# Attention heads of the second block: the values of one quad in front of the scores of the next

## The chip, the cores and the metric

The kernel runs on one core of one Trainium2 chip. The metric is the device time of one execution in microseconds (us), given as the median of several runs. The difference that a measurement of this kernel can tell from none is a few tenths of a per cent.

## The reference, cut to what matters

The program computes two blocks of two layers each over a sequence of 256 positions with 1024 features. The change touches only the mixing part of the second block, which in each of its two layers computes:

```
z = rms_norm(x) @ w_in                      # q, k, v of both branches, and the gate input zg
o_na = softmax(q k^T + bias_na) @ v         # 8 heads, neighbourhood attention
o_sw = softmax(q k^T + bias_sw, sink) @ v   # 8 heads over 2 key heads, sliding window
g    = sigmoid(zg + b_gate)                 # 2 x 1024 gates
x    = x + (g[0] * (o_na @ w_branch_na) + g[1] * (o_sw @ w_branch_sw)) @ w_out
```

In front of it and behind it stands a gated feed-forward layer. The 16 heads have 64 features each, and each softmax row has 256 scores.

## The kernel before

Every engine runs a list of instructions whose order is written out by hand in Python; there is no planner. The engines meet at semaphores.

**Weights.** All weights come as a stream of slabs through SyncE's queue (three buffers, `raw`). Half a slab is a *unit*. ScalarE rounds a unit to `w_hi` (L383), VectorE computes the rest, `w_lo` (L392), and TensorE uses both, so that float32 accuracy is reached with fast matmuls. The rings of `w_hi` and `w_lo` have four places; each split makes the unit three places ahead of the one in use.

**Heads.** They are worked in four quads of four heads (`pe_quads`, `HEADS2`). Quads 0 and 1 are the neighbourhood heads, quads 2 and 3 the sliding-window heads with a sink. For a quad q:

- `scores(q)` on TensorE (L803): 16 matmuls with 64 contracted rows, into the banks sc0, sc1, acc2, acc3, two heads to a pair.
- `first` on VectorE (L2048): bias and row extreme of each head, two instructions per head (four heads); it needs the pair's `sc_full` or `acc_full`.
- `exps` on ScalarE (L1894 for heads with a sink, L1897): the exponentials and their sums.
- `seconds` on VectorE (L2059 for heads with a sink, L2062, L2065): the sums' reciprocals, and four multiplications for two heads. The third multiplication comes before the second head of the two is ready.
- `turn` on TensorE (L814): four transposes of one head's probabilities into a tp bank; it needs `prob_ready` of that head and the bank. ScalarE copies them out (`copy`, L1904, `prob_t`, `prob_t2b`).
- `values(q)` on TensorE (L830): 16 matmuls with 64 output rows into a tp bank; it needs the four copies.
- `pairs(q)`: ScalarE rounds the result into `act_b` (L1911), and VectorE computes the rest (L2073), which releases the tp bank (`pair_lo`).

The four heads of the next quad use the same `prob` tiles as this quad's.

**Gate tiles.** Between these steps TensorE computes tiles of zg: one unit, eight chunks of two matmuls (L417 and L419 into acc0 or acc1 in turn). For each of them ScalarE splits a unit and copies a half (`gate_part`, L591), and VectorE splits a unit and adds (`gate_sum`, L597). Every second sum is followed by a multiplication on GpSimd (L2174). There are two gate tiles behind `scores(0)` and four in each quad but the last, which has two.

**Late transposes.** In quad 0, three fills of transposed queries and keys (L1795) are still to be made: `turn_late(late[0])` with two fills, `turn_late(late[1])` with one; ScalarE copies them out (`copies`, L1858).

**tp banks.** They are used in turn. `quad_fills` writes down the order of fills, so that every engine finds the same bank numbers and releases.

Behind the quads the branch matmuls begin (L426 to L428).

Of the kernel before, what the change touches and what calls it, by code (L numbers as in the profile page):

```python
# [175 lines left out]
def build(nc, a, out):  # L176
    ctx = ExitStack()
    with ctx:
# [181 lines left out]
        def value(b, name, n):  # L360

            return s[name], b.at(name) + n
# [128 lines left out]
        def next_tp(b, released_by):  # L491
            bank = (b.mark("tp") - 1) % 2
            n, before = b.fill(("tp", bank), released_by)
            return bank, n, before
# [230 lines left out]
        def heads_fill(b):  # L725
            return next_tp(b, (s["heads_t"], b.mark("heads")))
# [38 lines left out]
        def quad_fills(b):  # L765

            plan, late = [], {}
            for q in range(QUADS):
                f = {}
                for i in range(4 * q, 4 * q + 4):  # L770
                    kind, bank = SCORE_BANKS[i % 4]
                    full = sc_full if kind == "sc" else acc_full
                    k, before = b.fill((kind, bank), value(b, "score_seen", i + 1))
                    k = k if kind == "sc" else b.mark(f"acc_full{bank}")
                    f["sc", i] = (sc if kind == "sc" else acc)[bank], full[bank], k, before
                plan.append(f)
            for q in range(QUADS):
                for i in range(4 * q, 4 * q + 4):
                    plan[q]["tp", i] = next_tp(b, value(b, "probT_ready", i + 1))
                if q == 0:  # L780
                    late[0] = [(j, heads_fill(b)) for j in FILLS2[LATE2:LATE2 + 2]]
                pair = b.mark("pair")
                plan[q]["o"] = (*next_tp(b, (s["pair_lo"], pair)), pair)
                if q == 0:
                    late[1] = [(j, heads_fill(b)) for j in FILLS2[LATE2 + 2:]]
            return plan, late

        def pe_quads(pe, b, heads, gate, turn_late):


            fills, late = quad_fills(b)

            def scores(q):
                wait(pe, value(b, "heads_t", 4 if 4 * q < NA else 7))
                for i in range(4 * q, 4 * q + 4):
                    wait(pe, fills[q]["sc", i][3])
                for i in range(4 * q, 4 * q + 4, 2):
                    for t in range(T):
                        for j in (i, i + 1):
                            hd = heads[j]  # L800
                            bank, full, _, _ = fills[q]["sc", j]
                            rows = slice(hd["half"] * HD, (hd["half"] + 1) * HD)
                            mm = nc.tensor.matmul(bank[:, t * S:(t + 1) * S], hT2[rows, hd["q"], t * P:(t + 1) * P],  # L803
                                                  kT2[rows, hd["k"], :], start=True, stop=True)
                            if t == T - 1:
                                mm.then_inc(full, 1)

            def turn(i):
                bank, k, before = fills[i // 4]["tp", i]
                wait(pe, value(b, "prob_ready", i + 1))  # L810
                wait(pe, before)
                for k in range(T):
                    for t in range(T):
                        mm = nc.tensor.transpose(tp[bank][:, (k * T + t) * P:(k * T + t + 1) * P],  # L814
                                                 prob[i % PROBS][:, t * S + k * P:t * S + (k + 1) * P], ident[:, :])
                mm.then_inc(tp_full[bank], 1)

            def values(q):
                bank, _, before, _ = fills[q]["o"]
                wait(pe, value(b, "probT_ready", 4 * q + 4))  # L820
                if q == 0:
                    wait(pe, value(b, "z_act", len(G2)))
                    wait(pe, value(b, "z_dve", len(G2)))
                wait(pe, before)
                for i in range(4 * q, 4 * q + 4, 2):
                    to = tp[bank][:, i // 2 % 2 * S:(i // 2 % 2 + 1) * S]
                    for k in range(T):
                        for j in range(2):
                            v = heads[i + j]["v"]
                            mm = nc.tensor.matmul(to[j * HD:(j + 1) * HD, :], z2[:, k, v:v + HD],  # L830
                                                  probT2[i // 2 % 2][:, (2 * j + k) * S:(2 * j + k + 1) * S],
                                                  start=k == 0, stop=k == T - 1)
                mm.then_inc(tp_full[bank], 1)

            scores(0)
            gate()
            gate()
            for q in range(QUADS):
                last = q == QUADS - 1
                turn(4 * q)  # L840
                turn(4 * q + 1)
                gate()
                turn(4 * q + 2)
                turn(4 * q + 3)
                gate()
                if not last:
                    scores(q + 1)
                if q == 0:
                    turn_late(late[0])
                if not last:  # L850
                    gate()
                values(q)
                if q == 0:
                    turn_late(late[1])
                if not last:
                    gate()
# [818 lines left out]
        FILLS2, LATE2 = (0, 1, 4, 5, 2, 3, 6), 4  # L1675
# [169 lines left out]
        def act_layer2(act, b, l, next_gain):  # L1845
# [15 lines left out]
            for g, (c0, w) in enumerate(G2):  # L1861
# [23 lines left out]
                if g == 0:  # L1885
                    act_bcast(act, b)

            qf, late = quad_fills(b)

            def exps(i):  # L1890
# [16 lines left out]
            def pairs(q):  # L1907
                bank, k, _, _ = qf[q]["o"]
                act.wait_ge(tp_full[bank], k)
                c = HEADS2[4 * q]["chunk"]  # L1910
                nc.scalar.activation(act_b[:, c:c + 2, 0, :], tp[bank][:, :].rearrange("p (c s) -> p c s", s=S),  # L1911
                                     ACT.Copy).then_inc(s["pair_hi"], 1)
# [5 lines left out]
            def gate_part():  # L1918
                act_part(act, b, (b.at("part") + 1) % 2)
# [9 lines left out]
            for q in range(QUADS):  # L1929
                last = q == QUADS - 1  # L1930
                copy(4 * q)
                copy(4 * q + 1)
                split_next()
                gate_part()
                copy(4 * q + 2)
                copy(4 * q + 3)
                split_next()
                gate_part()
                if not last:
                    exps(4 * q + 4)  # L1940
                if q == 0:
                    copies(late[0])
                if not last:
                    exps(4 * q + 5)
                    split_next()
                    gate_part()
                pairs(q)
                if not last:
                    exps(4 * q + 6)
                if q == 0:  # L1950
                    copies(late[1])
                if not last:
                    exps(4 * q + 7)
                    split_next()
                    gate_part()
# [34 lines left out]
        def dve_layer2(dve, b, l, next_gain):  # L1990
# [46 lines left out]
            qf, late = quad_fills(b)  # L2037
# [31 lines left out]
            def pairs(q):  # L2069
                bank, _, _, k = qf[q]["o"]  # L2070
                dve.wait_ge(s["pair_hi"], k)
                c = HEADS2[4 * q]["chunk"]
                nc.vector.tensor_tensor(act_b[:, c:c + 2, 1, :], tp[bank][:, :].rearrange("p (c s) -> p c s", s=S),  # L2073
                                        act_b[:, c:c + 2, 0, :].bitcast(F32), ALU.subtract).then_inc(s["pair_lo"], 1)
# [5 lines left out]
            def gate_sum():  # L2080
                n = b.at("part") - part0
                dve_sum(dve, b, g2[:, n // 2, n % 2, :], (part0 + n + 1) % 2)
# [13 lines left out]
            for q in range(QUADS):  # L2096
                last = q == QUADS - 1
                split_next()
                gate_sum()
                split_next()  # L2100
                gate_sum()
                if not last:
                    for i in range(4 * q + 4, 4 * q + 8):
                        first(i)
                    split_next()
                    gate_sum()
                    seconds(4 * q + 4)
                pairs(q)
                if not last:
                    split_next()  # L2110
                    seconds(4 * q + 6)
                    gate_sum()
# [223 lines left out]
```

## Time and profile before

| | |
|---|---|
| median of 3 runs | 1680.75 us (1680.68 to 1680.98) |
| span of the profiled execution | 1678.3 us (its own time is not recorded; the span runs from its first to its last instruction) |
| TensorE busy | 1657.2 us, 99% of the span |
| VectorE, ScalarE, GpSimd busy | 74%, 59%, 11% |
| heads of the second block, layer 1 and layer 2 | about 839 to 909 us and 1375 to 1445 us |
| HBM | 311.24 MB read, 190 GB/s over the span |

A start and a duration are in us from the first instruction of the span. Matmuls overlap, so the length of a step on TensorE is read from its first start to the first start of the next step, not from durations. An entry in square brackets tells how long the engine was idle before an instruction and what ended it.

### The profile page before, as it was taken

Reading aid. Unit: us, or ns where it says so; the run is one execution under the profiler, and the core shown is the slowest. Engines: PE = TensorE matmul, PEld = TensorE weight load, DVE = VectorE, ACT = ScalarE, POOL = GpSimd, SP = SyncE. Lnnn points to the kernel's source line nnn. Section 1 sums busy time; section 2 is a strip of 40 time slices with the busy share of each in tenths; the row PEclk is TensorE's granted clock in tenths of the full one; section 3 lists DMA queues with packets and bytes.
Section 4 is the critical chain, followed back from the end, with each engine's and each line's share of the span. In section 5 each row is a group of like instructions: output and inputs, shape, how many; then the busy total and the mean of one; then the engine's idle time right before and its main releaser. Section 6 shows DMA issues by size and latency. Waiting matters only on the chain.

```text
span 1678.3 us, 25649 instructions
## 1 busy us (share of the span) xinstructions
PE 1657.2 (99%) x9974; PEld 1449.4 (86%) x9974; DVE 1236.7 (74%) x1982; ACT 989.4 (59%) x1656; POOL 189.3 (11%) x173
## 2 busy tenths in 40 slices
PE   7999999999999999999999999999999999999999
PEld 5788888878888888888888988888888888998888
DVE  7787765778776567876677878767776677778774
ACT  5776654577665455554577665545554467765542
POOL 2620000162100000000521000000000242100000
PEclk9999999999999999999999999999999999999999
DMA  7626555542755555556534555555555643355553
GB/s 283 202 103 212 179 210 196 210 146 102 263 180 210 193 196 188 188 201 248 204 102 147 181 191 185 201 204 193 181 199 200 252 165 127 139 184 192 198 201 126
DMA packets 62014, 313.97 MB, mean 187 GB/s; under 512 B 22681, under 2 KB 24349, under 8 KB 25286
## 3 DMA queue, kind: packets, MB, share of 16 engines
q1 hardware_dynamic: 60374, 303.92, 51.1%
q0 software_dynamic: 1232, 4.22, 0.8%
q10 hardware_dynamic: 288, 4.19, 0.7%
q8 instruction: 80, 1.31, 0.3%
q14 instruction: 40, 0.33, 0.1%
HBM read 311.24 MB, written 7.36 MB: 190 GB/s over the span
## 4 chain that ended last, share of the span: by engine, by line
PE 97%; ACT 2%; DVE 0%; DMA 0%; SPq 0%; issue 0%; DVEq 0%; ACTq 0%
PE acc L417 46%; PE acc L419 23%; PE acc L406 4%; PE acc L408 4%; PE acc L407 4%; PE acc L426 3%; PE acc L427 2%; PE acc L428 2%; PE tp L830 1%; PE tp L814 1%; PE acc L573 1%; ACT work L863 1%; PE sc L803 1%; PE acc L803 0%; PE sc L948 0%; ACT prob L863 0%
## 5 line engine op out<-in xcount | busy, mean ns | idle before, releaser
L392 DVE TENSOR_TENSOR w_lo<-raw,w_hi 128x1024 fp32r<-128x1024 f32 (+1 forms) x564 | 679.9, 1213 | 295.2 <-ACT w_hi L383 293.3
L383 ACT ACTIVATE w_hi<-raw 128x1024 fp32r<-128x1024 f32 (+1 forms) x564 | 583.3, 1039 | 185.6 <-PE acc L419 120.0
L417 PE MATMUL acc<-act_a,w_hi 128*128 128x512 f32 x1440 | 505.8, 395 | 0.0
L417 PE MATMUL acc<-hidden,w_hi 128*128 128x512 f32 x1216 | 421.8, 392 | 0.0
L419 PE MATMUL acc<-act_a,w_lo 128*128 128x256 f32 x1440 | 401.7, 279 | 0.0
L419 PE MATMUL acc<-hidden,w_lo 128*128 128x256 f32 x1216 | 338.9, 279 | 0.0
L417 PEld LDWEIGHTS acc<-act_a,w_hi 128*128 128x128 f32 x1440 | 269.7, 187 | 63.4 <-issue 3.5
L417 PEld LDWEIGHTS acc<-hidden,w_hi 128*128 128x128 f32 x1216 | 227.6, 187 | 51.2
L419 PEld LDWEIGHTS acc<-act_a,w_lo 128*128 128x128 f32 x1440 | 271.5, 189 | 0.1
L591 ACT COPY part<-acc 128x256 f32<-128x256 f32 x272 | 101.3, 373 | 281.0 <-PE acc L419 279.7
L417 PE MATMUL acc<-act_b,w_hi 128*128 128x512 f32 x688 | 239.4, 392 | 0.0
L419 PEld LDWEIGHTS acc<-hidden,w_lo 128*128 128x128 f32 x1216 | 229.2, 188 | 0.0
L419 PE MATMUL acc<-act_b,w_lo 128*128 128x256 f32 x688 | 192.7, 280 | 0.0
L417 PEld LDWEIGHTS acc<-act_b,w_hi 128*128 128x128 f32 x688 | 128.7, 187 | 28.3
L406 PE MATMUL acc<-w_hi,act_a 128*128 128x512 f32 (+2 forms) x352 | 133.5, 379 | 12.6 <-DVE w_lo L392 12.6
L408 PE MATMUL acc<-w_hi,act_a 128*128 128x512 f32 (+2 forms) x352 | 131.1, 372 | 0.0
L407 PE MATMUL acc<-w_lo,act_a 128*128 128x512 f32 (+2 forms) x352 | 130.9, 372 | 0.0
L419 PEld LDWEIGHTS acc<-act_b,w_lo 128*128 128x128 f32 x688 | 130.0, 189 | 0.1
L523 POOL TENSOR_TENSOR rstd<-ms,neg_half 128x2 f32<-128x2 f32 x10 | 10.7, 1065 | 1022.4 <-DVE ms L514 1022.4
L442 ACT ACTIVATE act_a<-x_res,pcol 128x256 fp32r<-128x256 f32 x64 | 31.8, 508 | 101.7 <-DVE x_res L605 92.4
L406 PEld LDWEIGHTS acc<-w_hi,act_a 128*128 128x128 f32 x352 | 66.9, 190 | 25.3 <-issue 14.7
L408 PEld LDWEIGHTS acc<-w_hi,act_a 128*128 128x128 f32 x352 | 66.7, 190 | 11.5
(234 smaller groups left out, 2066.5 us busy)
## 6 DMA issues: line engine op xcount, KB each, us to landing
raw<-in_slabs SPq DMA_DIRECT2D x282, 1024.0 KB, 4.8
na_skew<-in_rpb SPq DMA_DIRECT2D x32, 128.0 KB
na_bias<-na_skew ACTq DMA_DIRECT2D x2, 2048.0 KB, 8.3
t_skew<-t_by_distance POOLq DMA_DIRECT2D x2, 1024.0 KB, 14.1
t_bias<-t_skew POOLq DMA_DIRECT2D x1, 2048.0 KB, 10.3
x_res<-in_x SPq DMA_DIRECT2D x1, 1024.0 KB, 4.9
out_x<-x_res SPq DMA_DIRECT2D x8, 128.0 KB, 5.0
prow<-in_prow SPq DMA_DIRECT2D x1, 518.0 KB
```

Source lines behind the costliest of these rows:

```text
L383: nc.scalar.activation(w_hi[u % RING][:, 0:n], raw[j % RAW][:, (u % 2) * HALF:(u % 2) * HALF + n], ACT.Copy).then_inc(s["unit_hi"], 1)
L392: nc.vector.tensor_tensor(w_lo[u % RING][:, 0:n], raw[j % RAW][:, (u % 2) * HALF:(u % 2) * HALF + n], w_hi[u % RING][:, 0:n].bitcast(F32), ...
L406: nc.tensor.matmul(to, xh, wh, start=first and i == 0, stop=False)
L407: nc.tensor.matmul(to, xh, wl, start=False, stop=False)
L408: mm = nc.tensor.matmul(to, xl, wh, start=False, stop=last and i == n - 1)
L417: nc.tensor.matmul(bank[:, :], wh, src[:, c + i, :, :].rearrange("p i s -> p (i s)"), start=first and i == 0, stop=False, skip_group_check ...
L419: mm = nc.tensor.matmul(bank[:, S:2 * S], wl, src[:, c + i, 0, :], start=False, stop=last and i == n - 1, skip_group_check=True)
L426: nc.tensor.matmul(to, wh, src[:, c, 0, :], start=first, stop=False, skip_group_check=True)
L427: nc.tensor.matmul(to, wh, src[:, c, 1, :], start=False, stop=False, skip_group_check=True)
L428: return nc.tensor.matmul(to, wl, src[:, c, 0, :], start=False, stop=last, skip_group_check=True)
L442: nc.scalar.activation(to[:, n, 0, :], x[:, n, :], ACT.Identity, scale=gain[:, n:n + 1])\
L591: nc.scalar.copy(part[n % 2][:, :], acc[bank][:, 0:S]).then_inc(s["part_ready"], 1)
```

## The change

In each quad but the last, TensorE's order from the second gate tile on was: scores of the next quad, gate tile, values of this quad, gate tile. It becomes: values of this quad, scores of the next quad, gate tile, gate tile. In quad 0 the two late transposes come behind the scores as before, and the third now between the two gate tiles. In `quad_fills` the values' tp bank is taken before the late fills, not between them. ScalarE's and VectorE's `pairs(q)` move to the place in front of the next quad's `exps` and `first`. The last quad's order stays as it is. No instruction is added or removed.

```diff
@@ quad_fills
                     plan[q]["tp", i] = next_tp(b, value(b, "probT_ready", i + 1))
-                if q == 0:
-                    late[0] = [(j, heads_fill(b)) for j in FILLS2[LATE2:LATE2 + 2]]
                 pair = b.mark("pair")
                 plan[q]["o"] = (*next_tp(b, (s["pair_lo"], pair)), pair)
                 if q == 0:
+                    late[0] = [(j, heads_fill(b)) for j in FILLS2[LATE2:LATE2 + 2]]
                     late[1] = [(j, heads_fill(b)) for j in FILLS2[LATE2 + 2:]]
@@ pe_quads
                 turn(4 * q + 3)
                 gate()
+                values(q)
                 if not last:
                     scores(q + 1)
                 if q == 0:
                     turn_late(late[0])
                 if not last:
                     gate()
-                values(q)
                 if q == 0:
                     turn_late(late[1])
@@ act_layer2
                 gate_part()
+                pairs(q)
                 if not last:
                     exps(4 * q + 4)
...
                     split_next()
                     gate_part()
-                pairs(q)
-                if not last:
                     exps(4 * q + 6)
@@ dve_layer2
                 gate_sum()
+                pairs(q)
                 if not last:
                     for i in range(4 * q + 4, 4 * q + 8):
                         first(i)
                     split_next()
                     gate_sum()
                     seconds(4 * q + 4)
-                pairs(q)
-                if not last:
                     split_next()
                     seconds(4 * q + 6)
                     gate_sum()
```

## Rows read from the trace of the kernel before

**Rows 1.** The page, span and engines: busy us, share of the span, instructions.
```profile
span 1678.3 us, 25649 instructions
PE 1657.2 (99%) x9974; PEld 1449.4 (86%) x9974; DVE 1236.7 (74%) x1982; ACT 989.4 (59%) x1656; POOL 189.3 (11%) x173
```

**Rows 2.** Waits, 836 to 915 us: total us, times, longest us.
```profile
DVE w_lo L392 <- ACT w_hi L383: 15.3, 13, 2.2
```

**Rows 3.** Timeline of TensorE, quad 2 into quad 3, layer 1: start, duration, instruction.
```profile
889.49 0.28 PE L419 MATMUL acc<-act_a,w_lo 128*128 128x256 f32 x1
889.70 1.14 PE L803 MATMUL sc<-keys_t,heads_t 64*128 64x256 f32 x8
...
891.63 0.50 PE L417 MATMUL acc<-act_a,w_hi 128*128 128x512 f32 x1
891.97 0.28 PE L419 MATMUL acc<-act_a,w_lo 128*128 128x256 f32 x1
892.08 0.39 PE L417 MATMUL acc<-act_a,w_hi 128*128 128x512 f32 x1
...
894.64 1.08 PE L830 MATMUL tp<-prob_t,z 128*64 128x256 f32 x8
...
896.52 0.50 PE L417 MATMUL acc<-act_a,w_hi 128*128 128x512 f32 x1
...
899.45 1.03 PE L814 MATMUL tp<-ident,work 128*128 128x128 f32 x8
900.24 0.48 PE L417 MATMUL acc<-act_a,w_hi 128*128 128x512 f32 x1
```

**Rows 4.** Timeline of TensorE, the two gate tiles behind the first scores.
```profile
841.17 0.50 PE L417 MATMUL acc<-act_a,w_hi 128*128 128x512 f32 x1
...
846.93 1.03 PE L814 MATMUL tp<-ident,work 128*128 128x128 f32 x8
```

**Rows 5.** Timeline of TensorE's weight loads, first block's heads, layer 1.
```profile
100.05 0.63 PEld L996 LDWEIGHTS acc<-prob_t,z 128*64 128x64 f32 x8 [0.33 <-issue]
103.13 0.63 PEld L996 LDWEIGHTS acc<-prob_t,z 128*64 128x64 f32 x8 [0.17 <-issue]
```

**Rows 6.** Timeline of ScalarE and VectorE, values and pairs of quads 2 and 3.
```profile
896.64 0.60 ACT L1911 ACTIVATE act_b<-tp 128x512 fp32r<-128x512 f32 x1 [1.07 <-PE tp L830]
...
908.84 0.60 ACT L1911 ACTIVATE act_b<-tp 128x512 fp32r<-128x512 f32 x1 [1.51 <-PE tp L830]
...
909.47 0.69 DVE L2073 TENSOR_TENSOR act_b<-tp,act_b 128x512 fp32r<-128x512 f32 x1 [1.69 <-ACT act_b L1911]
```

**Rows 7.** Timeline of VectorE, quad 3's first and seconds, layer 1.
```profile
890.98 0.48 DVE L2048 CUSTOM_DVE_ANT_0 work<-sc,t_bias,neg_sink 128x256 f32<-128x256 f32 x1 [0.34 <-PE sc L803]
...
895.34 1.23 DVE L392 TENSOR_TENSOR w_lo<-raw,w_hi 128x1024 fp32r<-128x1024 f32 x1 [1.04 <-ACT w_hi L383]
...
897.22 1.14 DVE L2065 TENSOR_SCALAR work<-work,rinv 128x256 f32<-128x256 f32 x4
898.28 0.68 DVE L2073 TENSOR_TENSOR act_b<-tp,act_b 128x512 fp32r<-128x512 f32 x1
```

**Rows 8.** Timeline of TensorE and VectorE, the same places for quads 1 and 2.
```profile
862.43 1.14 DVE L2065 TENSOR_SCALAR work<-work,rinv 128x256 f32<-128x256 f32 x4
...
865.12 1.03 PE L814 MATMUL tp<-ident,work 128*128 128x128 f32 x8
...
872.56 1.13 PE L803 MATMUL sc<-keys_t,heads_t 64*128 64x256 f32 x8
...
874.21 0.48 DVE L2048 CUSTOM_DVE_ANT_0 work<-sc,t_bias,neg_sink 128x256 f32<-128x256 f32 x1 [0.71 <-PE sc L803]
...
880.45 1.14 DVE L2065 TENSOR_SCALAR work<-work,rinv 128x256 f32<-128x256 f32 x4
...
882.31 1.03 PE L814 MATMUL tp<-ident,work 128*128 128x128 f32 x8
```

**Rows 9.** Windows of the first block's heads: length, busy us of each engine, granted clock, DMA.
```profile
80.00:90.00 10.00, 8.14 (x57) 6.52 (x57) 7.92 (x36) 9.87 (x31) 2.76 (x2) 1.00 0.30 107
```

## Prediction

> **What bounds the kernel now.** I read the page first. TensorE is busy for 1657.2 us of a span of 1678.3 us [rows 1]; the reader should see that whatever takes TensorE's time here takes the kernel's time, and that work on the other engines is free as long as TensorE never waits for it. The view of waits over the heads of layer 1 came next. It names VectorE and ScalarE as waiting for each other, above all the 13 waits of the split [rows 2], and it holds no wait of TensorE for anybody. So the change can act in two ways only: on TensorE's own costs at the places where it goes from one kind of matmul to another, and by making TensorE wait where it does not now. For the first I read TensorE's timeline as lengths from start to start [rows 3, 4]; for the second the timelines of VectorE and ScalarE from the scores to the next quad's probabilities [rows 6 to 8].
>
> **TensorE's own costs.** In what follows G is a gate tile, S scores, V values, T two heads' transposes. Before, quad 2 runs S 1.93 us (889.70 to 891.63), G 3.01 (to 894.64), V 1.88 (to 896.52), G 2.93 (to 899.45), then T 0.79 (to 900.24): 9.75 us from S to T [rows 3]. After, it is V, S, G, G. The trace has S, G, G, T already, behind the first scores: the two G there take 5.76 us, from 841.17 to 846.93 [rows 4], against 3.01 + 2.93 = 5.94 when each has a narrow step around it. So V 1.88 + S 1.93 + 5.76 = 9.57 us plus x, where x is what it costs to go straight from V to S: a gain of 0.18 − x per quad. The trace never shows V directly in front of S. Bounds: below, nothing, if the two narrow shapes follow each other as equal ones do. Above, 0.2: in the first block the weight load of values idles 0.33 us directly behind scores and 0.17 behind transposes, 0.16 more [rows 5], rounded up. The nearest row for the way into S is the one from G: 889.49 to 889.70 is 0.21, where 891.97 to 892.08 shows 0.11 between the same neighbours inside a tile, so 0.10 [rows 3]. I take x = 0.1. In quad 0 the late transposes stand next to the values already, so only the way from G into V falls away, 0.10 by the same rows; with x it comes out at nothing. Two of the three quads by two layers: 4 × (0.18 − 0.1) = 0.3 us of gain, if nobody waits, and at most 4 × 0.18 + 2 × 0.10 = 0.9 us at x = 0.
>
> The Trainium skill, "TensorEngine Tiling (Array Packing)", section "Tiling Modes", says that a change of the tiling mode, though not one of the tile alone, drains TensorE. Here S has 64 rows and V 64 columns, so each is a mode of its own: by that rule a quad goes from four changes of mode (G-S, S-G, G-V, V-G) to three (G-V, V-S, S-G), which speaks for the change, and V to S is no free step. The trace agrees as far as the 0.10 goes; by the rule alone, six changes fewer would give 6 × 0.10 = 0.6 us of gain.
>
> **The moved scores, and who waits for them.** S now starts V's length and x later behind the second gate tile: 1.88 + 0.1 = 1.98 us. What hangs on it is this chain: `first` on VectorE, `exps` of two heads, a split and `gate_part` on ScalarE, the split and `gate_sum` on VectorE, then `seconds` for the first two heads, for which T waits. In that stretch the order on both engines is the same before and after, because `pairs` stood behind it and stands in front of it now. So the chain keeps its length and moves with its start.
>
> Does `pairs` hold the start up? ScalarE's part starts 2.00 us after V (894.64 to 896.64), VectorE's 0.63 us after that (908.84 to 909.47) [rows 3, 6]; with some 0.61 us until VectorE is free again (0.69 less the overlap of 0.08 that its four multiplications show between 897.22 + 1.14 and 898.28 [rows 7]) VectorE is free 3.24 us after V's start. `first` can begin 1.28 us after S (889.70 to 890.98) [rows 3, 7], that is 1.98 + 1.28 = 3.26 us after V's start. The two meet; `pairs` costs nothing where it now stands, and is 0.08 us late only at x = 0. The cover is TensorE's V and S themselves.
>
> How much slack had the chain? The four multiplications end at 897.22 + 1.14 = 898.36 for the second head; T starts at 899.45 and needs that head halfway, at 899.45 + 0.79 / 2 = 899.85 [rows 3, 7]. From the multiplication's end to TensorE's start I allow 0.1 us, an estimate: about one step of 0.11 us from matmul to matmul [rows 3]. Slack: 1.39 us. Shift: 1.98. So T's second half comes 0.59 us later than before. Its first half is ready 0.53 us earlier than the second (two of four multiplications over 1.06 us, 897.22 to 898.28) and would wait about as long.
>
> The same sum for quad 1 into quad 2: the multiplications end at 880.45 + 1.14 = 881.59, T needs them at 882.31 + 0.40 = 882.71, slack 1.02. But there `first` came 1.65 us after S (872.56 to 874.21) and not 1.28 [rows 8]; if it comes after 1.28 now, the shift is 1.98 − 0.37 = 1.61, and T is 0.59 us late again. If the 0.37 comes back, it is 0.96. For quad 0 into quad 1 the heads have no sink and the slack is wider: 865.12 + 0.40 − (862.43 + 1.14) − 0.1 = 1.85 us [rows 8], so T is 0.13 us late. There ScalarE's `copies` stand in the chain: they need the late transposes, which end some 1.9 us later too, as everything else in the chain does. The second late fill now waits for `pair_lo`, 3.24 us after V, while TensorE gets to it only 1.88 + 0.1 + 1.93 + 0.4 = 4.3 us after V: covered by S and the first fill. The gate sums, the weight ring and the banks stay covered: the unit for each gate tile is split three tiles ahead. `seconds` for the other two heads ends two to three us later relative to T's start but is wanted a whole gate tile after it, and since T itself is late it fits.
>
> TensorE has nothing else to do while it waits, since it takes its instructions in order: the G behind T is queued behind it, and everything after. Late is late: no later idle time absorbs it. SyncE's queue waits for VectorE's splits, which move by at most some 2 us, with three slab buffers ahead of use; no gain or loss from transfers.
>
> **Sum.** Per layer 0.13 + 0.59 + 0.59 = 1.31 us, in which TensorE's own gain is swallowed, because the chain and not TensorE then sets T. Twice that is 2.6 us. The sum is made on the profiled execution, whose span of 1678.3 us lies 2.45 us under the median of the runs; the difference lies around the span and is not touched. 1680.75 + 2.6 = 1683.4 us, 0.16% more.
>
> **Rivals.**
> - *The likeliest*: TensorE waits in front of or inside T at the three quads; 1683.4 us, chance 0.68.
> - *The chain keeps up* and only the changes of shape count: this needs `first` to start or the splits to run more than half a us earlier than I read. 1680.75 − 0.3 = 1680.4 us; 1680.15 if six changes of shape at 0.10 are saved outright, 1679.9 at x = 0. For it speaks that nothing on TensorE waits now; against it that 1.98 exceeds each slack. Chance 0.12. The rule of "TensorEngine Tiling (Array Packing)" in the Trainium skill, "Tiling Modes", is on this side.
> - *The other side, slower than the bound of 0.2%*: the chain itself becomes longer, by VectorE instructions that stretch or start late as the one 0.37 us late in quad 1 did [rows 8]. At each of six places, 6 × 0.37 = 2.2 us more: 1685.6 us. It decides from 0.8 us in all (3.4 − 2.6), that is from two or three such delays. Against it: the late start shows at one place and not in quad 3 [rows 7]. Chance 0.18, with the upper end of x in it (6 × 0.1 = 0.6 us more).
> - *The clock*: a wait of half a us could lower the granted clock. In the first block TensorE was busy only 8.14 of 10 us and the granted clock stayed 1.00, the level of 2.4 GHz [rows 9]. Chance 0.02; a us or two at the level of 1.2 GHz per quad would cost as much again, some 1689 us.
>
> **How the numbers follow.** A measurement of this kernel can tell about 0.2% from no change, 3.4 us here. The likeliest case's own range is 1682.2 (waits of 0.35 instead of 0.59) to 1684.6 (waits of 0.9, or x at 0.2 and one late start). Reaching towards the others until no more than 0.2 is left out gives 1681.0 to 1685.0. Slower by over 0.2% means over 1684.1: the third and fourth rival and little of the first, 0.20. Faster by over 0.2% has no mechanism, since the largest gain is 0.9 us: 0.02 for what I do not see. Within 0.2%: 0.78.
>
> **What would show it.** In the profile after, the waits should list TensorE's transposes (L814) as waiting for VectorE's multiplications (L2065), six times, 2 to 3 us in all; the two multiplications' ends should lie some 1.6 to 2 us later behind the second gate tile; V to S should be 1.9 to 2.1 us, and G, G, T 5.76. L2073 should start about 2.6 us after V, and L2048 right behind it. If TensorE shows no wait at L814, the prediction is wrong by its main term. If S starts over 0.2 us later than V's 1.88, x is wrong. If the sum is right at these places and the time is not, the difference was made elsewhere, in the late fills or the gate sums.

## The result, and the profile after

The changed kernel takes 1683.17 us (median of 17 runs, 1682.48 to 1684.26) against 1680.55 us before (17 runs, 1680.12 to 1681.52) measured beside it: a ratio of 1.0015 with a 95% interval of 1.0008 to 1.0022. It is slower by 2.6 us, clear of the noise, and still within the bound of 0.2%. The forecast was 1683.4 us.

The page of the changed kernel, span and engines. The span grew by 2.8 us, and TensorE's busy time by 1.0 of them [rows 1]; this is the first sign that it now stands still.

```profile
span 1681.1 us, 25649 instructions
PE 1658.2 (99%) x9974; PEld 1448.2 (86%) x9974; DVE 1236.4 (74%) x1982; ACT 988.8 (59%) x1656; POOL 189.3 (11%) x173
```

The waits of the changed kernel in the heads of layer 1 (who waited for whom, us in total, times, longest) have two lines that the view of before did not have. Layer 2 has the same two (with 0.8 as the longest in the first).

```profile
PEld tp L813 <- DVE work L2063: 1.7, 3, 0.7
...
PE tp L813 <- DVE work L2063: 0.8, 2, 0.4
```

L813 and L2063 are L814 and L2065 of the kernel before; the diff shifts the numbers. TensorE's transposes wait for VectorE's multiplications, in each of the three quads. The line of the weight loads (PEld) is the better one to read: a matmul row counts idle time only from the modelled end of the matmul before, so it misses quad 0 and, in quad 1, shows 0.42 us where the weight loads show 0.75. The start-to-start lengths below give what was really lost.

TensorE's timeline of the changed kernel, quad 1 into quad 2, layer 1:

```profile
872.96 1.08 PE L829 MATMUL tp<-prob_t,z 128*64 128x256 f32 x8
...
874.84 1.14 PE L802 MATMUL sc<-keys_t,heads_t 64*128 64x256 f32 x8
...
883.10 1.18 PE L813 MATMUL tp<-ident,work 128*128 128x128 f32 x8 [0.42 <-DVE work L2063]
884.03 0.47 PE L417 MATMUL acc<-act_a,w_hi 128*128 128x512 f32 x1
...
886.89 1.04 PE L813 MATMUL tp<-ident,work 128*128 128x128 f32 x8
...
890.63 1.08 PE L829 MATMUL tp<-prob_t,z 128*64 128x256 f32 x8
```

From the first narrow step to the transposes' end it is 884.03 − 872.96 = 11.07 us, where quad 2 before had 900.24 − 889.70 = 10.54 [rows 3]: 0.53 more. The two gate tiles behind the scores take 6.34 us (876.76 to 883.10) where they take 5.76 with nobody waiting [rows 4]: 0.58 of late start. The transposes themselves take 0.93 us instead of 0.79, because the second head is waited for as well: its multiplications end at 882.43 + 1.14 = 883.57 on VectorE, in the middle of them. Of this loss, 0.19 is paid for by TensorE's own gain, which vs_seconds_first below shows alone.

The chain of waits tells where it comes from. This is a stretch of the changed kernel's chain that ended last (start, length, what); before, such a stretch held nothing but TensorE.

```profile
873.03 1.90 PE tp L829 x16
874.93 0.02 issue
874.95 0.61 ACT act_b L1910
875.56 0.02 issue
875.59 0.44 DVE act_b L2071
876.03 0.17 issue
876.19 0.14 DVE work L2046
...
878.58 0.99 ACT work L1896 x4
879.57 0.96 ACT w_hi L383
880.53 0.02 issue
880.55 1.23 DVE w_lo L392
881.77 0.34 DVE branch_gates L597
882.11 0.08 DVE tot L2057
882.19 0.02 issue
882.21 0.19 DVE rinv L2060
882.40 0.02 issue
882.43 0.63 DVE work L2063 x2
883.05 0.04 issue
883.10 1.18 PE tp L813 x8
```

The reader should see three things in it. VectorE's `first` (L2046) starts right behind `pairs` (L2071). The exponentials of the first two heads are done at 879.57. And then 2.5 us go by with a weight split on ScalarE, one on VectorE and a gate sum, none of which the transposes need, before the sums are turned into reciprocals.

To add it up I use one length per layer, *the stage*: from the first step behind quad 0's second gate tile to the start of the last values. In it nothing but the change differs.

| | layer 1 | layer 2 | both, against before |
|---|---|---|---|
| before | 906.85 − 854.45 = 52.40 | 1442.79 − 1390.40 = 52.39 | |
| after | 908.35 − 854.79 = 53.56 | 1445.51 − 1391.99 = 53.52 | +2.29 |

By place, from the narrow step to the transposes' end: quad 0 goes from 11.46 to 11.53 (+0.07), quads 1 and 2 from 10.54 to 11.07 and 11.08 (+0.53 and +0.54). The rest of the span's 2.8 us lies outside the heads, above all 0.34 in front of them. That is no effect of the change: the code in front of the heads is the same in all ten kernels of this document, and in their profiled executions the first scores of layer 1 begin anywhere between 839.21 and 841.02 us.

### The profile page after: what moved, and what is told of

The parts are those of the page before. It is cut to its first block, busy times and chain, and to the rows that moved or that the text cites. A ratio compares the mean times of both kernels' runs of the same rounds, so it can differ in the third digit from the quotient of the medians.

```text
span 1681.1 us, 25649 instructions
## 1 busy us (share of the span) xinstructions
PE 1658.2 (99%) x9974; PEld 1448.2 (86%) x9974; DVE 1236.4 (74%) x1982; ACT 988.8 (59%) x1656; POOL 189.3 (11%) x173
## 4 chain that ended last, share of the span: by engine, by line
PE 95%; ACT 3%; DVE 1%; issue 0%; DMA 0%; SPq 0%; DVEq 0%; ACTq 0%
PE acc L417 45%; PE acc L419 23%; PE acc L406 4%; PE acc L408 4%; PE acc L407 4%; PE acc L426 3%; PE acc L427 2%; PE acc L428 2%; PE tp L813 1%; PE tp L829 1%; PE acc L573 1%; ACT work L862 1%; ACT w_hi L383 1%; DVE w_lo L392 0%; ACT work L1896 0%; PE sc L947 0%
## 5 line engine op out<-in xcount | busy, mean ns | idle before, releaser
L591 ACT COPY part<-acc 128x256 f32<-128x256 f32 x272 | 101.3, 372 | 282.1 <-PE acc L419 280.7
```

What stands on the lines that cost most here:

```text
L591: nc.scalar.copy(part[n % 2][:, :], acc[bank][:, 0:S]).then_inc(s["part_ready"], 1)
```

## The experiments

Each kernel was timed in 5 rounds beside the kernel before on the same chip. The 95% intervals of the ratios reach about 0.0009 (1.5 us) to either side, so that the smaller effects are read from the stage, in one profiled execution each. It tells about 0.1 us apart: the one gate tile between quad 1's two groups of transposes takes 2.85 to 2.91 us in kernels in which nothing waits there. Theory 1 says: the scores start one values' length later, the chain behind them keeps its length, and TensorE waits for its end. Its rival, theory 2, says: the order itself costs (late transposes, tp banks, `pairs` in front of `first`). The stage of every run is in a table behind the last experiment. All kernels compute the whole reference.

**vs_seconds_first: take the detour out of the chain.** In the changed kernel, `seconds` goes in front of the split and the gate sum:

```diff
                         first(i)
+                    seconds(4 * q + 4)
                     split_next()
                     gate_sum()
-                    seconds(4 * q + 4)
-                    split_next()
                     seconds(4 * q + 6)
+                    split_next()
                     gate_sum()
```

> The changed kernel, with VectorE's normalisation of the next quad's probabilities (seconds, both pairs of heads) moved in front of the weight split and the gate sum it stood behind. Theory 1 (the chain first, exponentials, split, gate sum, seconds starts 1.95 us later than before and TensorE's transposes wait for it): in the changed kernel's trace the multiplications end at 883.57 us although the exponentials of those two heads end at 879.47; without split and sum in between they end about 881.1, TensorE's transposes would be due at 882.5 and the wait is gone. What is left is TensorE's own gain from fewer changes of shape, 4 x 0.18 + 2 x 0.17 = 1.1 us: 1679.5 us, from values to the transposes' end 10.36 us instead of 11.07 in quads 1 and 2. At most 0.2 us of wait at the next pair of heads. Theory 2 (the order itself costs: late transposes, tp banks, pairs in front of first): the time stays at 1683.2 us.

Measured: 1679.65 us against 1680.96, ratio 0.9993 (0.9984 to 1.0002). The stage is 1.19 us shorter than before in both layers together, and 3.48 shorter than in the changed kernel. The waits hold no line of TensorE for VectorE. VectorE's and TensorE's timelines of this kernel:

```profile
880.59 1.14 DVE L2063 TENSOR_SCALAR work<-work,rinv 128x256 f32<-128x256 f32 x4
...
883.09 1.04 PE L813 MATMUL tp<-ident,work 128*128 128x128 f32 x8
883.88 0.48 PE L417 MATMUL acc<-act_a,w_hi 128*128 128x512 f32 x1
```

The values began at 873.53 in this run, so the transposes start 9.56 us behind them and end at 10.35, and the probabilities are ready 1.4 us ahead. The order of the tp banks, the late fills and `pairs` are those of the changed kernel, and so is TensorE's whole order; theory 2 falls.

**before_seconds_first: the control.** The same move in the kernel before:

```diff
                         first(i)
+                    seconds(4 * q + 4)
                     split_next()
                     gate_sum()
-                    seconds(4 * q + 4)
                 pairs(q)
                 if not last:
-                    split_next()
                     seconds(4 * q + 6)
+                    split_next()
                     gate_sum()
```

> The kernel before with the same move of seconds in front of split and gate sum: the control. Theory 1: TensorE waited for nothing there, so nothing changes, 1680.5 us within 0.5. A rival by which earlier splits or normalisations help or hurt anywhere (weight ring, VectorE's load) would move it by as much as it moves the changed kernel, about 3.5 us.

Measured: 1680.8 us against 1680.96, ratio 0.9999 (0.999 to 1.0007), the stage 0.04 us longer. The move is worth nothing where the chain has slack. So it helps the changed kernel only by removing the wait.

**vs_sum_behind: a smaller dose.** In the changed kernel only the gate sum goes behind `seconds`:

```diff
                     split_next()
-                    gate_sum()
                     seconds(4 * q + 4)
+                    gate_sum()
                     split_next()
```

> The changed kernel with only the gate sum (0.34 us) moved behind seconds of the first two heads: a smaller dose of the same. Theory 1: the probabilities are ready 0.34 us earlier, the delay of quads 1 and 2 falls from 0.53 to 0.19 us each, and quad 0 has no wait and gains 0.17: 4 x 0.19 - 2 x 0.17 = 0.4 us over the kernel before, 1681.0 us. From values to the transposes' end 10.73 us in quads 1 and 2. Theory 2: no change from 1683.2.

Measured: 1681.74 us against 1680.96, ratio 1.0004 (0.9995 to 1.0013). The stage is 0.49 us longer than before (0.4 expected), that is 1.8 less than in the changed kernel. 0.34 us in the chain are 0.33 us in the stage per quad: scores to transposes 7.93 us instead of 8.26. That is the rate of a chain that sets the time.

**vs_quads12 and vs_quad0: the change cut in two.** In one kernel the new order holds for quads 1 and 2, in the other for quad 0 with its late transposes and tp banks; the remaining quads keep the order of before. In both, `pairs` on ScalarE and VectorE goes along. On TensorE the first reads:

```diff
                 gate()
+                if q > 0:
+                    values(q)
                 if not last:
                     scores(q + 1)
...
-                values(q)
                 if q == 0:
+                    values(q)
                     turn_late(late[1])
```

> The change in quads 1 and 2 only; quad 0, its late transposes and its tp banks as in the kernel before. Theory 1 (the chain waits): each of the four places costs the 0.53 us that it costs in the changed kernel, from values to the transposes' end 11.07 us: 4 x 0.53 = 2.1 us, ratio 1.0013. Theory 2 (late transposes and bank order cost): nearly no change.

> The other part alone: the change in quad 0 only, with the late transposes and the order of the tp banks. Theory 1: 2 x 0.07 = 0.15 us more than before, no measurable change, 11.53 us from values to the transposes' end against 11.46 before. Theory 2: most of the 2.6 us.

Measured: vs_quads12 1682.84 us against 1680.71, ratio 1.0013 (1.0004 to 1.0022), stage +2.24. vs_quad0 1681.16 us, ratio 1.0002 (0.9994 to 1.0011), stage +0.14. The parts add up (2.38 against 2.29), and nearly all lies at the four places where heads with a sink come next.

**vs_pairs_behind: does `pairs` hold the chain up?**

```diff
-                pairs(q)
+                if q in (0, QUADS - 1):
+                    pairs(q)
                 if not last:
                     for i in range(4 * q + 4, 4 * q + 8):
                         first(i)
+                    if q > 0:
+                        pairs(q)
```

> The changed kernel with VectorE's pairs behind the four first, instead of in front of them, in quads 1 and 2: it takes away the 0.07 us by which pairs held the start. Theory 1: 4 x 0.07 = 0.3 us less than the changed kernel, ratio 1.0013 to 1.0014 against before, and from values to the transposes' end 11.00 us instead of 11.07. A rival by which pairs in front is what makes the chain late (0.6 us each) takes the whole loss away: no change against before.

Measured: 1682.72 us against 1680.71, ratio 1.0014 (1.0005 to 1.0022). At three of the four places, scores to transposes falls from 8.26 to 8.18 or 8.19 us, as expected. At the fourth, quad 1 of layer 1, it rises to 8.54, and the sum of both layers stays where it was (+2.32), so the 0.3 us less that was expected did not come. The reason for that one is in VectorE's timeline of this kernel, where the scores of quad 1 began at 875.57 and those of quad 2 at 893.52:

```profile
877.19 0.48 DVE L2046 CUSTOM_DVE_ANT_0 work<-sc,t_bias,neg_sink 128x256 f32<-128x256 f32 x1 [2.57 <-PE sc L802]
...
894.79 0.48 DVE L2046 CUSTOM_DVE_ANT_0 work<-sc,t_bias,neg_sink 128x256 f32<-128x256 f32 x1 [2.22 <-PE sc L802]
```

1.62 us behind the scores at the one, 1.27 at the other. It is the late start of [rows 8], which the changed kernel had lost. `pairs` in front costs 0.07 to 0.08 us per place; it is not what makes the chain late.

**sv_quads12: the other way to bring the two together.** In the kernel before, the values of quads 1 and 2 go directly behind the scores, so that the scores do not move:

```diff
                 if q == 0:
                     turn_late(late[0])
+                if q > 0:
+                    values(q)
                 if not last:
                     gate()
-                values(q)
                 if q == 0:
+                    values(q)
                     turn_late(late[1])
```

> The kernel before with the values directly behind the scores in quads 1 and 2, in front of two gate tiles; scores do not move, quad 0 and the other engines stay as they were. Theory 1: the chain starts where it did, its slack of about 1.4 us shrinks by 0.18 only, nobody waits, and the two gate tiles back to back save 0.18 us per quad, 4 x 0.18 = 0.7 us: 1679.8 us. Stage from scores to transposes 9.57 us instead of 9.75. A rival by which two narrow steps next to each other cost (a drain of 0.1 to 0.2 us each) gives 1680.3 us or no change, and one by which values near the scores slow the chain gives over 1681.

Measured: 1681.36 us against 1680.96, ratio 1.0002 (0.9994 to 1.0011), stage +0.33 where −0.7 was expected: a miss. The stretch from scores to the first transposes is 9.55 to 9.57 us at all four places, as expected. But the transposes of the third and fourth head now wait. Timelines of TensorE and ScalarE of this kernel, quad 1 into quad 2:

```profile
883.67 1.04 PE L814 MATMUL tp<-ident,work 128*128 128x128 f32 x8
884.46 0.48 PE L417 MATMUL acc<-act_a,w_hi 128*128 128x512 f32 x1
...
887.44 1.18 PE L814 MATMUL tp<-ident,work 128*128 128x128 f32 x8
888.38 0.47 PE L417 MATMUL acc<-act_a,w_hi 128*128 128x512 f32 x1
```

```profile
881.04 0.37 ACT L591 COPY part<-acc 128x256 f32<-128x256 f32 x1 [0.97 <-PE acc L419]
```

The first gate tile ends behind the values, so ScalarE stands idle for 0.97 us in front of `gate_part` (L591). Most of that is made up again, because `pairs` on ScalarE now finds the values ready, where before it stood idle 0.71 us for them: the exponentials of the third and fourth head end 0.24 us later behind the scores (10.12 us instead of 9.88). But the second transposes are due 0.19 us earlier, and between those exponentials and the second `seconds` stands another weight split. VectorE's timeline of this kernel:

```profile
885.22 1.23 DVE L392 TENSOR_TENSOR w_lo<-raw,w_hi 128x1024 fp32r<-128x1024 f32 x1 [1.29 <-ACT w_hi L383]
886.37 0.15 DVE L2061 TENSOR_TENSOR tot<-esum,esink 128x4 f32<-128x4 f32 x1
```

`seconds` (L2061) starts 12.25 us behind the scores, 12.01 in the kernel before (872.56 to 884.57). The second transposes start 0.11 us late and take 0.94 us instead of 0.79: 0.26 lost against 0.19 saved, at four places.

**sv_seconds_first: the same with the detour cut.** The move of `seconds` of before_seconds_first is added to sv_quads12, with the same diff.

> The kernel before with scores directly in front of values in quads 1 and 2, and VectorE's seconds in front of split and gate sum. In sv_quads12 the first gate tile ended 1.9 us later behind the scores, so ScalarE's gate_part (0.97 us idle) and the gate sum came late, and seconds behind them. Theory 1: with seconds in front of the gate sum that detour is cut, TensorE never waits, and the four places save 4 x 0.18 = 0.7 us: ratio 0.9996, from scores to transposes 9.56 us. If two narrow shapes side by side have a price of their own when scores come first, the stage stays over 9.6 us although nothing waits.

Measured: 1679.59 us against 1680.71, ratio 0.9994 (0.9985 to 1.0003), stage −0.72 as expected, no wait of TensorE for VectorE, and 9.55 to 9.57 us from scores to transposes at all four places. ScalarE is as late as in sv_quads12 (0.97 us idle in front of L591), but the second `seconds` no longer stands behind the split; VectorE's timeline of this kernel, scores at 874.34:

```profile
884.50 0.16 DVE L2061 TENSOR_TENSOR tot<-esum,esink 128x4 f32<-128x4 f32 x1 [1.50 <-ACT work L1899]
```

It starts 10.16 us behind the scores, right behind the exponentials. So the miss of sv_quads12 was the chain's second return, with the weight split in it. Two narrow shapes side by side have no price of their own in this order either.

| kernel | stage, layer 1 | stage, layer 2 | both, against before |
|---|---|---|---|
| before | 52.40 | 52.39 | |
| after | 53.56 | 53.52 | +2.29 |
| vs_quads12 | 53.51 | 53.52 | +2.24 |
| vs_quad0 | 52.47 | 52.46 | +0.14 |
| vs_pairs_behind | 53.74 | 53.37 | +2.32 |
| vs_sum_behind | 52.68 | 52.60 | +0.49 |
| vs_seconds_first | 51.80 | 51.80 | −1.19 |
| before_seconds_first | 52.40 | 52.43 | +0.04 |
| sv_quads12 | 52.57 | 52.55 | +0.33 |
| sv_seconds_first | 52.04 | 52.03 | −0.72 |

vs_seconds_first has the shortest stage of all, and its timed median lies under both kernels. It is faster than the changed kernel beyond doubt (their intervals against the kernel before end at 1.0002 and begin at 1.0008); that it is faster than the kernel before (by 1.3 us in the medians) is shown by its stage and not by its interval, which reaches 1.0002.

## Why the prediction was right

- *The mechanism* was the forecast one. TensorE waits at its transposes for VectorE's multiplications in all three quads of both layers, as the waits and the chain show, and the wait goes when the chain is shortened and only then. The sum was 2.6 us; the stage has 2.29, the medians 2.6 and the spans 2.8. The mechanism as measured is worth 2.3, so that the sum meets the medians to 0.2 us is partly luck; the interval of the ratio allows 1.3 to 3.7 us.
- *The signs*: the wait shows six times in the weight loads, 1.7 us in each layer and 3.4 in all, where 2 to 3 were named. "G, G, T 5.76" could not hold together with a wait at T: the two gate tiles take 6.34 us in quads 1 and 2, and 5.75 or 5.76 where vs_seconds_first takes the wait away.
- *The shift* of 1.98 us: measured in quad 2, `first` began 893.87 − 890.63 = 3.24 us after the values, and 1.28 behind the scores before [rows 3, 7], a shift of 1.96. In quad 1 it is 876.19 − 872.96 = 3.23 against 1.65 [rows 8], 1.58 where 1.61 was forecast. The chain kept its length as read: from `first` to the multiplications 6.24 us before (890.98 to 897.22) and 6.23 after (893.87 to 900.10).
- *The term x*, the way from values to scores, was put at 0.1 and is 0: scores begin 1.88 us behind the values (872.96 to 874.84), the same as a gate tile did [rows 3]. Where nothing waits, values, scores and two gate tiles take 9.56 us, against 9.75 before. So TensorE's own gain is larger than forecast: in vs_seconds_first 0.19 us in each of quads 1 and 2 and 0.15 or 0.16 in quad 0, 1.06 us for the six places instead of 0.3, and above the bound of 0.9, which took 0.10 as quad 0's most. The rest of that kernel's 1.19 is in the gate tiles behind, which take up to 0.06 us more or less in any kernel. The rule of the Trainium skill that speaks for the change ("TensorEngine Tiling (Array Packing)", "Tiling Modes": a change of mode drains TensorE) has its six changes fewer at 0.18 each on average here, not at the 0.10 of the entry alone. But values to scores is a change of mode too, and the trace shows no price for it. In quads 1 and 2 the 0.18 that the prediction read was right and its x took more than half of it away; in quad 0 it had priced only the way into a narrow step, and not the way out.
- *The slack* was read 0.06 us too small: I allowed 0.1 us from VectorE's end to TensorE's start, and the chain shows 0.04. This is, to 0.02 us, why each late quad measured 0.53 us and not 0.59, and quad 0 0.07 and not 0.13: over six places it is the 0.3 us by which the stage stays under the sum.
- *The cover for `pairs`*: right to 0.08 us. With x = 0 it is those 0.08 late that the prediction named, and vs_pairs_behind gave them back at three of four places.
- *The late start of 0.37 us* in quad 1 was taken not to come back; it did not, 1.35 us instead of 1.65. It did come back in vs_pairs_behind. So the forecast was right there by luck, without having known why.
- *The late transposes, the second late fill, the weight ring, SyncE's queue*: no wait of TensorE at any of them, and vs_quad0 shows 0.14 us in all. The second `seconds` fitted in the changed kernel, as forecast, because the first transposes were late; sv_quads12 shows how near it was.
- *The clock* stayed at 1.00 in the whole execution, the level of 2.4 GHz, with TensorE's waits of about half a us in it. No rival's mechanism set the time.

## What to carry to other kernels

When a step on a saturated engine is moved back, find the chain that starts with it and returns to the same engine, and compare its slack with the shift: what exceeds the slack is lost in full, and a gain at the moved step itself is swallowed. Look then for work in the chain that the waiting engine does not need. Here a weight split and a gate sum stood between exponentials and reciprocals; taking them out turned +2.3 us into −1.2. And look at every return of the chain, not only the first: sv_quads12 kept the first one on time and lost at the second.

## What the runs showed of the hardware that was not expected

- Each time the two narrow steps stood side by side instead of one gate tile apart, in quads 1 and 2, it saved 0.19 us (9.75 to 9.56 us), the same whether scores or values came first, while going from one narrow shape to the other cost nothing that could be seen (1.88 us for values in front of scores as in front of a gate tile; 1.92 or 1.93 for scores in front of values as in front of a gate tile).
- In layer 1, the first `first` with a sink starts 1.62 to 1.65 us behind its scores instead of 1.27 or 1.28, in all six kernels in which VectorE waits for these scores directly (before, before_seconds_first, vs_quad0, vs_pairs_behind, sv_quads12, sv_seconds_first). It does not in the four in which VectorE comes from `pairs`, with 1.35 or 1.36 us, nor at any later place or in layer 2. It is the first instruction with `t_bias` and `neg_sink` that the program runs at all. What makes it late stays open; no run here was made for it.
